# Causal attention walked from the widest query block to the narrowest

## The edit

The four blocks are visited as 3, 2, 1, 0. Counters of semaphores and alternating PSUM banks follow the turn, and widths, token ranges and the column of the head's scale follow the block. The number of instructions and their shapes stay as they are.

```diff
+        def block_of(n):
+
+            return TT - 1 - n // 8
 ...
                 def scores(n):
-                    i, h = n // 8, n % 8
+                    i, h = block_of(n), n % 8
                     w = (i + 1) * P
 ...
-                    for kb in range(n // 8 + 1):
+                    for kb in range(block_of(n) + 1):
                         last = nc.tensor.transpose(S(2 + n % 2)[:, kb * P:(kb + 1) * P], probs(n)[:, kb * P:(kb + 1) * P], ident)
 ...
                 def weigh_quad(quad):
 
-                    i = quad // 2
+                    i, turn = block_of(4 * quad), quad // 2
                     pe.wait_ge(pT_copied, layer * per.pT_copied + 4 * quad + 4)
-                    if quad % 2 == 0 and i >= 2:
-                        pe.wait_ge(b_lo, layer * per.b_lo + 2 + i - 1)
+                    if quad % 2 == 0 and turn >= 2:
+                        pe.wait_ge(b_lo, layer * per.b_lo + 2 + turn - 1)
 ...
-                                last = mm(S(4 + i % 2)[64 * par:64 * par + 64, j * P:(j + 1) * P], vtm[:, kb, h * 64:h * 64 + 64],
-                                          turned_probs(8 * i + h)[:, kb * P:(kb + 1) * P], start=kb == 0, stop=kb == i, skip_group_check=True)
+                                last = mm(S(4 + turn % 2)[64 * par:64 * par + 64, j * P:(j + 1) * P], vtm[:, kb, h * 64:h * 64 + 64],
+                                          turned_probs(8 * turn + h)[:, kb * P:(kb + 1) * P], start=kb == 0, stop=kb == i, skip_group_check=True)
 ...
-                def outputs_high(i):
-                    act.wait_ge(pv_done, layer * per.pv_done + 2 * i + 2)
+                def outputs_high(turn):
+                    i = block_of(8 * turn)
+                    act.wait_ge(pv_done, layer * per.pv_done + 2 * turn + 2)
 ...
                 for n in range(32):
-                    w = (n // 8 + 1) * P
+                    w = (block_of(n) + 1) * P
 ...
-                    w = (n // 8 + 1) * P
-                    last = CST["causal"][1]
+                    i = block_of(n)
+                    w = (i + 1) * P
+                    last, at = CST["causal"][1], i * HEADS + n % HEADS
```

More of the change, by code:

```diff
@@ L1638, in _ @@
                 f(headstat[:, 2], headstat[:, 0], ACT.Copy, scale=-1.0).then_inc(scale_negated, 1)
-                def outputs_high(i):
-                    act.wait_ge(pv_done, layer * per.pv_done + 2 * i + 2)
-                    nc.scalar.copy(bHi[:, :, i * P:(i + 1) * P], S(4 + i % 2).rearrange("p (j n) -> p j n", j=4)).then_inc(b_hi, 1)
+                def outputs_high(turn):
+                    i = block_of(8 * turn)
+                    act.wait_ge(pv_done, layer * per.pv_done + 2 * turn + 2)
+                    nc.scalar.copy(bHi[:, :, i * P:(i + 1) * P], S(4 + turn % 2).rearrange("p (j n) -> p j n", j=4)).then_inc(b_hi, 1)
                 def scale_probs(n):
-                    w = (n // 8 + 1) * P
+                    w = (block_of(n) + 1) * P
                     act.wait_ge(pinv_ready, layer * per.pinv_ready + n + 1)
@@ L2237, in row_max @@
                         dve.wait_ge(prob_done, layer * per.prob_done + n - 1)
-                    w = (n // 8 + 1) * P
-                    last = CST["causal"][1]
-                    nc.vector.tensor_tensor_reduce(S(n % 2)[:, 0:w], S(n % 2)[:, 0:w], cst[:, last - w:last], headstat[:, 2, n:n + 1], -NEG, ALU.add, ALU.min,
+                    i = block_of(n)
+                    w = (i + 1) * P
+                    last, at = CST["causal"][1], i * HEADS + n % HEADS
+                    nc.vector.tensor_tensor_reduce(S(n % 2)[:, 0:w], S(n % 2)[:, 0:w], cst[:, last - w:last], headstat[:, 2, at:at + 1], -NEG, ALU.add, ALU.min,
                                                    negmax[:, n % 2:n % 2 + 1]).then_inc(row_max_done, 1)
                 def copy_turned(n):
-                    w = (n // 8 + 1) * P
+                    w = (block_of(n) + 1) * P
                     dve.wait_ge(pT_done, layer * per.pT_done + n + 1)
@@ L2254, in invert_sum, with outputs_low @@
                     nc.vector.reciprocal(pinv[at], psums[at]).then_inc(pinv_ready, 1)
-                def outputs_low(i):
-                    dve.wait_ge(b_hi, layer * per.b_hi + 2 + i + 1)
-                    tt_(bLo[:, :, i * P:(i + 1) * P], S(4 + i % 2).rearrange("p (j n) -> p j n", j=4), bHi[:, :, i * P:(i + 1) * P].bitcast(F32), ALU.subtract).then_inc(b_lo, 1)
+                def outputs_low(turn):
+                    i = block_of(8 * turn)
+                    dve.wait_ge(b_hi, layer * per.b_hi + 2 + turn + 1)
+                    tt_(bLo[:, :, i * P:(i + 1) * P], S(4 + turn % 2).rearrange("p (j n) -> p j n", j=4), bHi[:, :, i * P:(i + 1) * P].bitcast(F32), ALU.subtract).then_inc(b_lo, 1)
                 for n in range(32 + 2):
```

## What the kernel has to compute

```
def causal_block_attention(q, k, v):            # q, k: (1, 512, 8, 96); v: (1, 512, 8, 64)
    qb = q.reshape(b, nb, 128, h, dq).transpose(1, 0, 2, 3, 4)
    def one_block(args):
        q_blk, i = args
        q_pos = i * 128 + jnp.arange(128)
        sc = jnp.einsum('bqhd,bkhd->bhqk', q_blk, k) * dq ** -0.5
        sc = jnp.where(key_pos[None, :] <= q_pos[:, None], sc, -jnp.inf)
        return jnp.einsum('bhqk,bkhv->bqhv', softmax(sc), v)
    out = lax.map(one_block, (qb, jnp.arange(nb)))
```

## Where the time went without the edit

| what | value |
|---|---|
| median of 3 runs | 1751.6 us |
| the profiled execution's own time | 1752.67 us |
| its span | 1750.8 us |
| TensorE matmul busy | 1738.3 us (99%) |
| VectorE busy | 968.1 us (55%) |
| ScalarE busy | 686.2 us (39%) |
| GpSimd busy | 1066.3 us (61%) |
| chain that ended last, TensorE | 96% |
| attention of layer 0, first scores to last | 302.4 to 360.0 us |

### Profiler output for the unedited kernel

The page is one execution under the profiler, slowest core; times in us unless marked ns, Lnnn a source line. Parts: engine busy times, 40 slices in busy tenths (PEclk is TensorE's granted clock), DMA queues, the critical chain, the costliest instruction groups (busy, mean ns, idle before and its releaser), DMA issues.

```text
span 1750.8 us, 26238 instructions
## 1 busy us (share of the span) xinstructions
PE 1738.3 (99%) x9974; PEld 1425.2 (81%) x9974; DVE 968.1 (55%) x1569; ACT 686.2 (39%) x1237; POOL 1066.3 (61%) x572
## 2 busy tenths in 40 slices
PE   8999999999999999999999999999999999999999
PEld 7787888778888888888887888887888888888887
DVE  7796637653543445444576966376443435444445
ACT  6433316550104444444355243166411054444443
POOL 6544367245665777777874534662456657777776
PEclk9999999999999999999999999999999999999999
DMA  6222133123225666666442221321322356666655
GB/s 202 85 73 74 50 97 102 44 97 96 85 96 172 157 172 164 158 173 162 133 157 78 80 62 61 97 97 37 110 95 86 97 162 161 159 175 160 168 157 144
DMA packets 58896, 207.16 MB, mean 118 GB/s; under 512 B 6369, under 2 KB 8705, under 8 KB 58785
## 3 DMA queue, kind: packets, MB, share of 16 engines
q1 hardware_dynamic: 47520, 164.94, 29.4%
q0 software_dynamic: 9216, 33.56, 10.2%
q10 hardware_dynamic: 2048, 7.10, 1.1%
HBM read 184.61 MB, written 4.19 MB: 108 GB/s over the span
## 4 chain that ended last, share of the span: by engine, by line
PE 96%; ACT 1%; DVE 1%; issue 0%; DMA 0%; POOL 0%; SPq 0%; DVEq 0%; ACTq 0%; POOLq 0%
PE ps L669 23%; PE ps L671 22%; PE ps L670 22%; PE ps L1276 6%; PE ps L1278 6%; PE ps L1277 6%; PE ps L1148 2%; PE ps L1157 1%; PE ps L1170 1%; PE ps L688 1%; PE ps L912 1%; PE ps L899 0%; PE ps L949 0%; PE ps L1220 0%; PE ps L935 0%
## 5 line engine op out<-in xcount | busy, mean ns | idle before, releaser
L669 PE MATMUL ps<-hHi,wHi 128*128 128x512 f32 x1360 | 552.9, 407 | 0.0
L671 PE MATMUL ps<-hHi,wLo 128*128 128x512 f32 x1360 | 530.3, 390 | 0.0
L670 PE MATMUL ps<-hLo,wHi 128*128 128x512 f32 x1360 | 529.9, 390 | 0.0
L569 POOL TENSOR_SCALAR wHi<-wraw 128x1024 fp32r<-128x1024 f32 x168 | 181.5, 1080 | 492.2 <-PE ps L671 475.2
L574 POOL TENSOR_TENSOR wLo<-wraw,wHi 128x1024 fp32r<-128x1024 f32 x168 | 415.7, 2475 | 13.9
L600 POOL TENSOR_TENSOR wLo<-w,wHi 128x1024 fp32r<-128x1024 f32 x96 | 237.3, 2488 | 131.8 <-ACT wHi L1705 131.8
L669 PEld LDWEIGHTS ps<-hHi,wHi 128*128 128x128 f32 x1360 | 255.5, 188 | 59.1 <-issue 6.9
L670 PEld LDWEIGHTS ps<-hLo,wHi 128*128 128x128 f32 x1360 | 255.8, 188 | 54.5 <-issue 3.8
L671 PEld LDWEIGHTS ps<-hHi,wLo 128*128 128x128 f32 x1360 | 255.3, 188 | 54.4
L1276 PE MATMUL ps<-wHi,fHi 128*128 128x512 f32 x448 | 174.3, 389 | 0.0
L1277 PE MATMUL ps<-wLo,fHi 128*128 128x512 f32 x448 | 174.3, 389 | 0.0
(11 more groups left out here) (338 smaller groups left out, 2676.2 us busy)
## 6 DMA issues: line engine op xcount, KB each, us to landing
wraw<-stream SPq DMA_DIRECT2D x224, 512.0 KB, 3.5
w<-stream SPq DMA_DIRECT2D x64, 512.0 KB, 4.3
w<-w POOLq DMA_DIRECT2D x32, 512.0 KB, 6.9
b<-stream SPq DMA_DIRECT2D x16, 512.0 KB, 3.5
b<-stream POOLq DMA_DIRECT2D x16, 512.0 KB, 6.2
w<-stream POOLq DMA_DIRECT2D x16, 512.0 KB, 8.2
xin<-x SPq DMA_DIRECT2D x4, 512.0 KB, 6.2
y<-x ACTq DMA_DIRECT2D x1, 2048.0 KB, 9.3
```

Source lines behind the costliest of these rows:

```text
L569: nc.gpsimd.tensor_scalar(wHi[:, slot], wraw[:, slot % RAW], 1.0, 0.0, ALU.mult, ALU.add).then_inc(unit_high, 1)
L669: mm(o, lh[lc], rh[rc], start=start, stop=False)
L670: mm(o, lh[lc], rl[rc], start=False, stop=False)
L671: return mm(o, ll[lc], rh[rc], start=False, stop=stop)
```

## Timing with the edit

The edit hardly moved the run time (+0.14%).

With the blocks taken widest first the kernel takes 1754.23 us (median of 22 runs, 1753.89 to 1755.8) against 1751.68 us (22 runs) before: a ratio of 1.0014, 95% interval 1.0008 to 1.0020. That is 2.55 us lost. `sum_av` is line 1193 of the new kernel and 1189 of the old one, and the scores are lines 1152 and 1148.

The account below looks back on a forecast made before the run. TensorE was taken to bound the attention stage; 0.2 us saved at the start, 0.3 us lost in the narrow block and 1.3 us at the end make 1.4 us per layer, 2.8 us in two: 1754.4 us, between 1751.0 and 1758.0.

Parts of the forecast that it names:

- TensorE bounds the stage, and only short waits can move: Attention stage: TensorE busy almost throughout with the same matmuls; order moves only short waits at start, narrow block and end.
- End of attention: From last scores to `sum_av`: TensorE's filler shrinks more than the softmax, wait 1.6 instead of 0.3 us, 1.3 us lost per layer.
- Start: Wide first step of attention: slower row maximum and exponential, but more scores to cover them; 0.2 us saved per layer.
- narrow block: Narrow block now runs with output copies and the `au` tile on steps of about 1 us; 0.3 us lost per layer.
- the walk: Pass over the attention blocks: start (0.2 us saved) and narrow block (0.3 us lost) together, 0.1 us lost per layer.
- The strongest way to the other side: After the last scores: ScalarE starts Gelu table and activations sooner, `sum_av` not late; 1750.5 us, no separate chance given.

## Looking back

### Why the prediction was right, and which terms were off

The prediction was 1754.4 us and the kernel took 1754.23 us, 2.55 us more than before. The main cause of the loss: TensorE waits at the channel sum of the squared activations that follow attention, 1.37 us per layer counted from start to start, where it waited 0.30 us before (by the weight load's row 1.6 us against 0.6 us). With that sum moved three contraction steps later and the reversed order kept, the wait was gone and the kernel took 1751.52 us.

*TensorE bounds the stage, and only short waits can move.* Right. The change runs the same 9,974 matmul instructions at full granted clock, and the whole difference lies between the first scores and the sum: 68.9 us instead of 67.6 us in each layer, 2 x 1.3 = 2.6 us. TensorE's matmul busy time even fell, from 1738.3 to 1737.0 us, while the kernel became slower; its share is 99% on both pages. The Trainium skill, page "Perfetto Trace Analysis", section "Identifying the Most-Contended Engine", calls matmul busy share a poor measure of how close a kernel is to its limit, since matmuls are pipelined; this trace agrees in so far as overlapping matmuls hide part of a wait: the rows ahead of the sum last 0.39 us each but start 0.23 us apart, so the sum's own row shows 1.22 us of a wait of 1.37 us.

*End of attention: 1.3 us lost per layer.* The mechanism was right and the size somewhat too large. TensorE's remaining work after the last scores was put at 7.3 us; up to where the sum could start it is 368.51 + 0.23 - 361.54 = 7.20 us, against 369.33 + 0.23 - 360.03 = 9.53 us before. The wait before, put at 0.3 us, was 0.30 us. Only the other side was under-estimated: the last softmax was expected to shorten by 0.9 us, and the time from the last scores to the sum fell by 1.26 us, from 9.83 to 8.57 us. So the wait is 1.37 us instead of 1.6 us, and 1.07 us per layer is lost there (1.09 us in layer 1) instead of 1.3 us. Behind the softmax nothing moved: from the Gelu table load to the sum it is 6.92 us in both orders.

That fixed part begins with a table load of 1.28 us, and the first activation starts 0.02 us after it ends. The Trainium skill, page "ScalarE: Activation LUTs", section "What ACT_TABLE_LOAD costs", states about 1283 ns for the load, which the trace bears out, and a further drain of about 1380 ns at every switch, which this trace does not show: before, the last row scaling ends at 362.92 us, the load runs from 362.94 to 364.22 us and the activation starts at 364.24 us.

*Start (0.2 us saved) and narrow block (0.3 us lost), 0.1 us lost together.* Together about right, apart not. From the first scores to the last matmul ahead of the sum it takes 0.21 us more in layer 0 and 0.14 us more in layer 1. The same can be read at the last scores: they end 60.2 us after the first ones start, against 57.6 us before, 2.5 to 2.6 us more; of that, 2.3 us is work that only changed places (1.90 - 0.59 us of weighing a quad and 3 x 0.33 us of turning probabilities used to come behind the last scores). But by the matmul rows the start saved nothing. The 1.05 us of idle time that the forecast began from holds 0.62 us of a wait of 0.73 us that ends ahead of the first scores and that both kernels have; from the first scores on TensorE idled 0.43 us at the start before and idles 0.62 us now. In the narrow block a turn of probabilities has its weight load wait 0.56 us for ScalarE, shortly after an output copy of 0.68 us on VectorE, but the matmul rows show only 0.12 us of idle time there, where 0.3 us was forecast. How the 0.1 to 0.2 us divides was not measured alone. It is also below what the medians resolve: with three, two, one and then four key blocks, where the narrow block carries copies too, the kernel took 1751.99 us, ratio 1.0000 (0.9990 to 1.0009).

So the total came out right, at about 1.26 us per layer for a forecast 1.4 us, with the end forecast at 1.3 and measured at 1.07 to 1.09, and the walk forecast at 0.1 and measured at 0.14 to 0.21. That the sum is nearer than its parts is in part luck: the end was too large, the walk too small, and inside the walk a saving that was not there was set against a loss that was too large.

*The strongest way to the other side, ScalarE relieved early.* It happened in part and did not suffice. Counted from the end of the last scores the Gelu table load starts 363.19 - 361.54 = 1.65 us later, where it was 362.94 - 360.03 = 2.91 us: 1.26 us sooner, 0.36 us more than was counted on. With TensorE's work 0.1 us shorter than put, that took the wait from the forecast 1.6 us to 1.37 us, not away. The time given for that case, 1750.5 us, does not follow from the start's saving alone, 2 x 0.2 us, which would give 1751.2 us; with the old wait of 0.3 us gone as well it would be 1750.6 us.

The cause is shown from two sides. Keeping the order and moving the sum takes the loss away. Keeping the sum's place and changing the order of the blocks turns it on and off with the width of the last one: two, three, four and then one key block took 1754.42 us with the long wait (1.2 us by the matmul's row), and three, two, one, four took 1751.99 us with the wait of before.

### What to carry to other kernels

Where steps of unequal size are pipelined over several engines, the last step decides two things at once: how long the other engines' drain takes, and how much work the bounding engine has left to bridge it. Here TensorE's work after the last scores, the bridge, shrank by 2.33 us and the drain by 1.26 us, so ending on the small step lost 1.07 us per layer. Before ordering the steps for a short drain, look at the first wait behind the loop; if one independent operation can be moved across it, as the sum was here, the order hardly matters any more (0.67 us by the medians with the sum moved in both orders, 2.55 us without).

### What the runs showed that was not expected

Moving the sum also helps the kernel before: with its order kept and the sum three contraction steps later it took 1750.85 us, some 0.9 us under its 1751.7 to 1751.8 us by the medians, although the interval of the ratio, 0.9985 to 1.0004, does not rule out no gain. The traces, one execution of each, show where it comes from. From the first scores of layer 0 to those of layer 1 it is 869.08 us before and 868.65 us with the sum moved, and from the first scores of layer 1 to the start of the last matmul of the kernel 575.66 and 575.28 us: 0.43 and 0.37 us less, 0.8 us in all. So the wait of 0.6 us that the profile shows on a weight load alone, 0.30 us from start to start, cost time before as well.
